# Low-weight products of the up projection as a second group in each block

### Which function is being tuned?

```python
def conv_glu_ffn(a, w_up, conv_w, conv_b, w_down):   # a: (1, 512, 2048), w_up: (2048, 11264)
    L = a.shape[1]
    up = a @ w_up
    gate, val = up[..., :D_FF], up[..., D_FF:]       # D_FF = 5632
    gp = jnp.pad(gate, ((0, 0), (CONV_WIDTH - 1, 0), (0, 0)))
    gc = conv_b
    for j in range(CONV_WIDTH):
        gc = gc + gp[:, j:j + L] * conv_w[j]
    return (jax.nn.silu(gc) * val) @ w_down
```

### Which lines change?

In each block of the up projection the loop over the eight slices is parted in two: first the eight products with high weights, then the eight with low weights. The wait ahead of the block is now for the high part of the weights, and the wait for the low part stands between the two groups.

```diff
             def fast_pair(i, c, first=False):
 
                 for b in range(PRODUCTS):
-                    pe.wait_ge(blk_lo, num(i, FAST_UNROLL * PRODUCTS, PRODUCTS * c + b + 1))
+                    pe.wait_ge(blk_hi, num(i, FAST_UNROLL * PRODUCTS, PRODUCTS * c + b + 1))
                     if first:
                         pe.wait_ge(xb_lo_made, MADE_BEFORE[b])
...
                         nc.tensor.matmul(place(c, b, 0, 2), w_h[:, ks], xb[b][:, k, :, :].rearrange("p e t -> p (e t)"),
                                          start=fresh and k == 0, stop=False, skip_group_check=True)
+                    pe.wait_ge(blk_lo, num(i, FAST_UNROLL * PRODUCTS, PRODUCTS * c + b + 1))
+                    for k in range(HALF_K):
+                        ks = slice(k * P, (k + 1) * P)
                         last = nc.tensor.matmul(place(c, b), w_l[:, ks], xb[b][:, k, 0, :], start=False,
                                                 stop=k == HALF_K - 1, skip_group_check=True)
                     last.then_inc(product_done, 1)
```

### Where does the old version spend its time?

One profiled execution on the slowest core, in us unless ns is written; L12 is line 12 of the kernel. 1 busy time (PEld: TensorE's weight loads), 2 busy tenths in 40 slices (PEclk: granted clock), 3 DMA queues, 4 the chain that ended last, 5 costly groups with the idle time before them and its releaser, 6 DMA issues.

```text
span 2222.1 us, 28976 instructions
## 1 busy us (share of the span) xinstructions
PE 2188.6 (98%) x10892; PEld 1844.0 (83%) x10892; DVE 1392.5 (63%) x1731; ACT 886.0 (40%) x1000; POOL 305.1 (14%) x332
## 2 busy tenths in 40 slices
PE   9999999999999899999999999999999999999997
PEld 7887877878888788888888888888888888888886
DVE  7476236553358888888888888886333333346444
ACT  6222236542242545545445454544222221226333
POOL 6992005000000111111111111110000000000001
PEclk9999999999999999999999999999999999999999
DMA  6423221233433677777777777776233332233222
GB/s 218 133 74 95 100 96 50 81 116 123 165 108 115 182 196 200 208 209 204 206 202 191 197 208 210 203 204 244 96 130 117 120 115 101 93 112 110 99 94 76
DMA packets 106038, 322.05 MB, mean 145 GB/s; under 512 B 8225, under 2 KB 56993, under 8 KB 85633
## 3 DMA queue, kind: packets, MB, share of 16 engines
q1 hardware_dynamic: 76112, 268.39, 33.7%
q0 software_dynamic: 29872, 52.96, 13.0%
HBM read 299.30 MB, written 22.02 MB: 145 GB/s over the span
## 4 chain that ended last, share of the span: by engine, by line
PE 87%; POOL 5%; DVE 4%; DMA 1%; ACT 1%; issue 1%; SPq 0%; DVEq 0%; ACTq 0%; POOLq 0%
PE bank L986 22%; PE bank L672 17%; PE bank L674 17%; PE bank L673 17%; PE bank L988 11%; DVE w_lo L1918 1%; PE bank L774 1%; DMA w_raw<-in_w_up 1%; DMA Y<-in_x 1%; DVE xs_lo L1538 1%; DVE x_block L1912 0%; PE bank L850 0%; DVE Y L1631 0%; POOL QKV L2245 0%; POOL QKV L2265 0%
## 5 line engine op out<-in xcount | busy, mean ns | idle before, releaser
L986 PE MATMUL bank<-x_block,w_hi 128*128 128x512 f32 x2240 | 778.1, 391 | 5.7 <-DVE w_lo L1918 1.9
L988 PE MATMUL bank<-x_block,w_lo 128*128 128x256 f32 x2240 | 629.1, 281 | 0.0
L1068 ACT ACTIVATE w_hi<-w_raw 128x2048 fp32r<-128x2048 f32 (+1 forms) x134 | 222.5, 1661 | 738.1 <-PE bank L674 730.7
L986 PEld LDWEIGHTS bank<-x_block,w_hi 128*128 128x128 f32 x2240 | 419.6, 187 | 98.3 <-DVE w_lo L1918 4.9
L672 PE MATMUL bank<-xs_hi,w_hi 128*128 128x512 f32 x1152 | 456.1, 396 | 4.2 <-DVE xs_lo L1540 2.0
L674 PE MATMUL bank<-xs_hi,w_lo 128*128 128x512 f32 x1152 | 449.3, 390 | 0.0
L673 PE MATMUL bank<-xs_lo,w_hi 128*128 128x512 f32 x1152 | 449.0, 390 | 0.0
L988 PEld LDWEIGHTS bank<-x_block,w_lo 128*128 128x128 f32 x2240 | 423.3, 189 | 0.0
L1516 DVE TENSOR_TENSOR w_lo<-w_raw,w_hi 128x2048 fp32r<-128x2048 f32 (+1 forms) x136 | 271.8, 1999 | 107.3 <-ACT w_hi L1068 104.6
L672 PEld LDWEIGHTS bank<-xs_hi,w_hi 128*128 128x128 f32 x1152 | 216.6, 188 | 53.2 <-issue 5.0
L673 PEld LDWEIGHTS bank<-xs_lo,w_hi 128*128 128x128 f32 x1152 | 216.8, 188 | 46.5 <-issue 2.6
(11 more groups left out here) (342 smaller groups left out, 2321.6 us busy)
## 6 DMA issues: line engine op xcount, KB each, us to landing
w_raw<-in_w_up SPq DMA_DIRECT2D x48, 1024.0 KB, 5.0
w_raw<-in_w_down SPq DMA_DIRECT2D x64, 704.0 KB, 4.1
Y<-in_w_up SPq DMA_DIRECT2D x40, 1024.0 KB, 6.3
w_raw<-in_w_in SPq DMA_DIRECT2D x31, 1024.0 KB, 4.9
Y<-in_w_up POOLq DMA_DIRECT2D x59, 512.0 KB, 6.7
Y<-in_w_up SPq DMA_DIRECT2D x39, 512.0 KB, 7.8
w_raw<-in_w_out SPq DMA_DIRECT2D x16, 1024.0 KB, 5.0
w_raw<-in_w_pg SPq DMA_DIRECT2D x16, 1024.0 KB, 4.8
```

Source lines behind the costliest of these rows:

```text
L986: nc.tensor.matmul(place(c, b, 0, 2), w_h[:, ks], xb[b][:, k, :, :].rearrange("p e t -> p (e t)"), start=fresh and k == 0, stop=False, ski ...
L988: last = nc.tensor.matmul(place(c, b), w_l[:, ks], xb[b][:, k, 0, :], start=False, stop=k == HALF_K - 1, skip_group_check=True)
L1068: nc.scalar.activation(w_hi[c % 2][:, 0:width], w_raw[c % 2][:, 0:width], ACT.Copy).then_inc(hi_made, 1)
```

### How long did it take before?

| | |
|---|---|
| time, median of 3 runs | 2224.26 us (2223.41 to 2225.18) |
| the profiled execution's own time | 2223.99 us |
| its span, first to last instruction | 2222.1 us |
| granted TensorE clock, mean | 0.996 of full speed |
| TensorE products, busy | 2188.6 us (98%), 10892 instructions |
| TensorE weight loads, busy | 1844.0 us (83%) |
| VectorE busy | 1392.5 us (63%) |
| ScalarE busy | 886.0 us (40%) |
| GpSimd busy | 305.1 us (14%) |

### Did it help?

The edit hardly moved the run time (+0.24%).

| | before | after |
|---|---|---|
| time, median of 11 runs each | 2224.18 us (2223.41 to 2225.20) | 2229.92 us (2229.20 to 2230.51) |
| ratio, with its 95% interval | | 1.0024 (1.0017 to 1.0032) |
| span of the profiled execution | 2222.1 us | 2228.6 us |
| up projection, first product to the first one of the next stage | 784.5 us | 790.3 us |
| from there to the start of the last product | 691.7 us | 691.7 us |

A forecast was written before the change was run, and what follows sets the result against it. TensorE was taken to bound the up projection. Block pace unchanged at 8 x 0.345 = 2.8 us, added waits about nothing, and 1 us less waiting for low weights gave 2223.3 us, between 2217 and 2236.

The forecast's parts named there:

- The pace of a block: Up projection, each block: eight high-weight products at 0.23 us and eight low at 0.115 still sum to 2.8 us.
- four rows of the old order: Profile rows of TensorE's alternating products, read as 0.23 us per high-weight product, 0.115 per low, together 0.345 us.
- some 780: Up projection on TensorE: 2240 pairs of products at 0.345 us each were said to take some 780 us.
- within 0.2%: Whole kernel: time stays within 0.2% of before, chance 0.64; faster by more had 0.13, slower by more 0.23.
- The waits: Start of the up projection: of 1.9 us TensorE waits for low weights in two places, 1 us counted as saved.
- The added wait: Middle of each of the 280 blocks: passed while earlier products still stream, so it costs about nothing.
- The strongest way to slower: Low-weight runs: loads every 0.115 us can't keep up seven times in a row; 15 ns each, 29 us, giving 2253 us.

### Why was the prediction wrong?

**The pace of a block is where it failed.** The forecast was 2223.3 us, 0.9 us less than before; the kernel took 2229.92, 5.7 us more. The prediction took 0.23 us for a product with high weights and 0.115 us for one with low weights from four rows of the old order, where the two kinds alternate, and held that eight of each must sum to the same 2.8 us in any order. That is the step that failed. The distances from one start to the next belong to the succession, not to the product, and to the place of the input too. With the order alone changed, and the wait left where it was, the kernel took 2229.59 us for 2224.46, ratio 1.0024 (1.0014 to 1.0033), and the blocks behind the first three pairs of tiles, where TensorE no longer waits, took 2790 to 2803 ns for 2773 to 2781. That is 146.6 ns for each round of seven blocks, 5.4 us over these 37 rounds, out of 5.7 us lost in all. **The main cause of the slower time is the grouped order itself: in four of the seven blocks it costs at the passages between the two groups, in the other three every pair of products is slower.**

- In the four blocks whose input lies low in SBUF (the lower tiles), settled runs are no slower: 226.7 ns for a high product and 120.0 for a low one are together the 346.7 of an alternating pair. Each passage from a low run to a high one costs 27 ns in its first five products, and each passage back gives 7.5, which leaves 20 in three of these blocks and, as the fourth already had a slower head in the old order, 11 in that one. With groups of four, twice as many passages, such a block lost 33 ns for 20; with the low group first in two blocks, the block whose high run followed another high run lost its long products and fell to 2766 ns, below the 2773 of the old order; with all products of one length the long products vanished in blocks that followed one with an input of the same place. But the price of a passage is not a fixed one: with the low group first in two blocks two passages of seven were gone, and a round still took 19,573 ns, as the upper blocks lost the 23 ns that the lower ones saved.
- In the three blocks whose input lies high (the upper tiles), a pair of products takes 350 ns for 347 in groups of four as of eight. The place matters there: with the upper tiles moved by 32 bytes, two of these blocks went from 2800 to 2785 ns, and one from 2803 to 2812.

**The rows that would have warned were there.** Before the change, products of 512 columns that followed each other in the stage behind already showed different mean durations by their input: 389 ns on mid_b, in the lower tiles, and 395 on mid_a, in the upper ones, of the same shape, with the same weight tiles and at the same clock.

```profile
L672 PE MATMUL bank<-mid_a_hi,w_hi 128*128 128x512 f32 x352 | 139.1, 395 | 0.0
L672 PE MATMUL bank<-mid_b_hi,w_hi 128*128 128x512 f32 x352 | 137.0, 389 | 0.0
```

From start to start they were 233.3 and 226.7 ns apart, the two paces of the high runs after the change, and neither is the 228.4 or 230.0 ns of the alternating order. A kind of product with two paces in one trace is no term to be moved to a new order unchanged. For runs of low products that trace had no such rows, so the sum of a block could not have been had from it. The four rows themselves give 0.34 us for a pair, and 2240 times the 0.345 us taken is 773 us, not some 780. Rounded to 0.01 us, moreover, the four rows could not have shown 20 ns in a block; 5.4 us over 259 blocks is 0.7% of a block's 2.8 us, so that a forecast of the whole within 0.2%, which had the chance 0.64, needed the pace of the new order to about 0.5%. That the time lies inside the stated 2217 to 2236 us is no merit of the reasoning: the one way to slower that was worked out gave 2253 us, by another mechanism.

**The waits: removed, but worth nothing.** The prediction counted 1 us of the 1.9 that TensorE waited for low weights, as the wait for silu_g behind them, for a copy that ScalarE makes of an earlier sum, could swallow part. Only one of the two waits for low weights stands ahead of it; the longer one comes later:

```profile
741.50 0.50 PE L986 MATMUL bank<-x_block,w_hi 128*128 128x512 f32 x1 [0.75 <-DVE w_lo L1918]
746.20 0.47 PE L986 MATMUL bank<-x_block,w_hi 128*128 128x512 f32 x1 [1.61 <-ACT silu_g L1378]
754.13 0.50 PE L986 MATMUL bank<-x_block,w_hi 128*128 128x512 f32 x1 [1.20 <-DVE w_lo L1918]
```

Still nothing was left: in the change the wait for silu_g grew from 1.6 to 3.0 us, and with the wait moved alone, in the old order, TensorE waited 1.4 us for low weights inside the blocks, the first three pairs of tiles took 65.70 us for 65.68 and the kernel 2224.17 for 2224.46. ScalarE's copy ended 14.2 us after the first product before the change and 14.1 with the wait moved alone, so TensorE only arrived earlier at it.

**The added wait costs nothing, as forecast.** With the wait inside each block and the old order the blocks behind the first three pairs took 2773 to 2781 ns, the same as before.

**The strongest way to slower does not fit.** It let loads every 0.115 us fall behind, at an assumed 15 ns for each of seven low products in a run, 105 ns a block. In the lower blocks eight low products in a run did take longer than in the old order, 952 ns for 933, but the block whose high run lost its long products was faster than before with the same slow low run; in the upper blocks, which lost most, eight low products became shorter, 933 ns for 947. The loss also did not shrink with shorter low runs: with groups of four it was 33 ns in a lower block, for 20. The records of the loads stayed the same, with a median of 187 to 189 ns before and after. The Trainium skill, in "TensorE: Matmul & The Clock Gate", section "LDWEIGHTS (loading the stationary operand)", gives a load as its columns over 1.2, from which 107 ns is an estimate for 128 columns. The records here are longer than that, and the measurement decides; the 116.7 to 120.0 ns from start to start with a load behind each product are above it too.

What stays open is the mechanism inside the chip. The runs show that in the lower tiles a change from short to long products, or from an upper input to a lower one, is followed by some long products, and that a run settles to another pace in the upper tiles than in the lower; none of them shows what in the reading of the input, the loading of the weights or the writing of the sums makes it so. With all products of one length every load also has more time, so that run does not tell the lengths from the loads.

### What carries over to other kernels?

A stream of products that leaves TensorE no idle time still has a pace, and it is set by which product follows which and by where the input lies, so a regrouping that keeps every product can cost 0.7% of the stage, as here; read it as the number of products in a fixed stretch, since busy shares don't show it. Take the pace for a forecast from a stretch in the same succession, and where there is none, give the sign no confidence. A wait that is shortened at the start of a stage pays only if the next wait doesn't hang on another engine.

### What did the runs show of the hardware that was not expected?

- Equal products of 512 columns, each with its own load and at the full clock, follow each other after 226.7 ns (lower tiles) or 233.3 ns (upper tiles) in the mean, by the place of the input. The Trainium skill, "TensorE: Matmul & The Clock Gate", section "Back-to-back issue gap", gives 512 / 2.4 + 2.5, about 216 ns, for the isolated gap; here both paces are longer, and the measurement decides.
- Eight floats of padding in each partition, which move the upper tiles and the other buffers behind them by 32 bytes, took 3.3 us off the changed kernel (2226.65 us for 2229.92), 2.7 of them behind the up projection by the traces. Which places are the good ones was not found out.
- The pattern behind a passage in the lower tiles repeats to the nanosecond: 235.8, 228.4, 232.5, 230.8 and then 226.7 ns stood behind a passage from short to long products and behind one from upper to lower input alike, with groups of eight in 37 rounds. It is not the only one: with the low group first in two blocks, the block S1 had just 232.5, 230.8 and then 226.7 ns behind its first product.
- In the changed kernel's profile the granted clock was 0.94 in the stretch from 731.8 to 760 us, where it was 1.00 before: behind the 3.0 us of idle time for silu_g some microseconds ran at 1.2 GHz, the lower of the two levels. One group of eight high products there took 3.50 us in place of 2.1. The three pairs at the start took 66.05 us with it, and 65.82 with the order alone changed, where it did not happen.

```profile
731.80:760.00 28.20, 25.21 (x134) 0.94 0.67 187
```
